# Hybrid linear-attention block on 8 cores: the order of key sums, key norms, gate bias and gate product in the projection stage

**Trace summary.** The page is one execution under the profiler, slowest core; times in us unless marked ns, Lnnn a source line. Parts: engine busy times, 40 slices in busy tenths (PEclk is TensorE's granted clock), DMA queues, the critical chain, the costliest instruction groups (busy, mean ns, idle before and its releaser), DMA issues. The chain is left out here.

```text
span 1085.8 us, 19222 instructions; the slowest of 8 cores (1071.4 to 1085.8 us)
## 1 busy us (share of the span) xinstructions
PE 1009.6 (93%) x7350; PEld 895.6 (82%) x7350; DVE 654.9 (60%) x1356; ACT 505.4 (47%) x1094; POOL 299.3 (28%) x386
## 2 busy tenths in 40 slices
PE   3698999999999999999888989999999999999996
PEld 0397989989898998988777978877887489999995
DVE  1586566575756657435788767766585354444444
ACT  1545344252534425146636878585522354444442
POOL 0161514314151431204215825785520000000000
PEclk9989899998989899898999989999998898888898
DMA  9934352625345261638744543121065514444430
GB/s 279 331 97 131 105 181 74 195 57 187 91 153 178 76 195 57 216 115 268 201 121 134 172 123 99 59 60 59 27 208 165 184 41 176 173 175 175 174 136 40
DMA packets 56109, 154.41 MB, mean 142 GB/s; under 512 B 6705, under 2 KB 34129, under 8 KB 47698
## 3 DMA queue, kind: packets, MB, share of 16 engines
q1 hardware_dynamic: 56018, 153.18, 44.1%
HBM read 123.92 MB, written 29.25 MB: 141 GB/s over the span
## 5 line engine op out<-in xcount | busy, mean ns | idle before, releaser
L520 PE MATMUL acc<-h_hi_r,first_r 128*128 128x256 f32 x640 | 121.1, 289 | 6.5 <-DVE h_lo_r L809 6.0
L684 ACT ACTIVATE ytmp<-ytmp 128x512 f32<-128x512 f32 x38 | 24.1, 634 | 194.8 <-DVE ytmp L890 194.7
L520 PEld LDWEIGHTS acc<-h_hi_r,first_r 128*128 128x128 f32 x640 | 103.3, 197 | 6.9 <-DVE h_lo_r L809 6.1
L529 PE MATMUL acc<-w_hi_r,h_hi_r 128*128 128x512 f32 (+1 forms) x296 | 106.6, 360 | 0.0
L529 PE MATMUL acc<-w_hi_r,h_lo_r 128*128 128x512 f32 (+1 forms) x296 | 104.4, 353 | 0.0
L529 PE MATMUL acc<-w_lo_r,h_hi_r 128*128 128x512 f32 (+1 forms) x296 | 104.3, 352 | 0.0
L2799 PE MATMUL ga<-h_hi,gu_hi 128*128 128x256 f32 x352 | 102.4, 291 | 0.7 <-DVE h_lo_r L2957 0.7
L2799 PE MATMUL ga<-h_hi,first_r 128*128 128x256 f32 x352 | 102.4, 291 | 0.0
L2799 PE MATMUL ga<-h_lo_r,gu_hi 128*128 128x256 f32 x352 | 102.4, 291 | 0.0
L520 PE MATMUL acc<-h_hi_r,w_lo_r 128*128 128x256 f32 x320 | 96.7, 302 | 0.0
L520 PE MATMUL acc<-h_lo_r,w_hi_r 128*128 128x256 f32 x320 | 96.6, 302 | 0.0
(11 more groups left out here) (392 smaller groups left out, 2574.2 us busy)
## 6 DMA issues: line engine op xcount, KB each, us to landing
records<-recb SPq DMA_DIRECT2D x9, 2832.0 KB, 14.8
first<-w_gate_up SPq DMA_DIRECT2D x22, 1024.0 KB, 7.5
mod_w<-w_mod_rest SPq DMA_DIRECT2D x128, 128.0 KB, 2.2
wd<-w_down SPq DMA_DIRECT2D x22, 512.0 KB, 5.1
w_lo<-w_piece SPq DMA_DIRECT2D x4, 2048.0 KB, 13.8
xt<-x_chain_t SPq DMA_DIRECT2D x7, 1024.0 KB, 6.7
rin_even<-records SPq DMA_DIRECT2D x12, 512.0 KB, 3.9
first<-records SPq DMA_DIRECT2D x22, 256.0 KB, 5.1
```

Of the source, the lines that this page charges most:

```text
L520: mm = pe.matmul(a[:, c * BT:(c + 1) * BT], w[:, k, at], h[:, k, :], start=k == 0 and n == 0, stop=k == KD - 1 and n == 2)
L529: mm = pe.matmul(a[:, 0:GROUP_COLS[g]], h[:, k, tok], w[:, k, :], start=k == 0 and n == 0, stop=k == KD - 1 and n == 2)
L684: act.activation(y, y, ACT.Silu).then_inc(silu_done, 1)
```

**Starting point.**

| | before |
|---|---|
| time, median of 2 runs | 1086.07 us (1084.63 to 1087.51) |
| the profiled execution's own time | 1087.66 us |
| its span, slowest core (core 2) | 1085.8 us |
| spans of the 8 cores | 1071.4 to 1085.8 us |
| mean granted TensorE clock, core 2 | 0.941 |
| TensorE busy | 1009.6 us (93%) |
| VectorE busy | 654.9 us (60%) |
| ScalarE busy | 505.4 us (47%) |
| GpSimd busy | 299.3 us (28%) |

**Reference program.**

```python
def project_side(h, n_rows, w_in, conv_w, a_log, dt_bias, gla_w2, gla_b):
    p = (h @ w_in).astype(jnp.float32)
    aq, ak, av, az, abeta, aa, bq, bk, bv, bg, blr = jnp.split(p, points, axis=-1)
    qkv = jax.nn.silu(centred_conv_rows(jnp.concatenate([aq, ak, av], axis=-1), conv_w, n_rows))
    aq, ak, av = jnp.split(qkv, 3, axis=-1)
    beta = jax.nn.sigmoid(abeta)
    g = -jnp.exp(a_log) * jax.nn.softplus(aa + dt_bias)
    gk = jnp.einsum('blnr,nrk->nblk', blr, gla_w2)
    gk = jax.nn.log_sigmoid(gk + gla_b) / GLA_NORMALIZER
    return {'a_q': l2norm(aq) * A_DK ** -0.5, 'a_k': l2norm(ak), 'a_v': av, 'a_beta': beta, 'a_g': g, 'a_z': az,
            'b_q': bq * B_DK ** -0.5, 'b_k': bk, 'b_v': bv, 'b_gk': gk, 'b_g': bg}

def l2norm(t):
    return t * lax.rsqrt(jnp.sum(t * t, axis=-1, keepdims=True) + EPS)
```

**Patch.** TensorE: the two key sums of squares come ahead of the transpose of the narrow columns (LR); in blocks 1 to 7 the gate product G comes behind job B1. ScalarE: both key norms come ahead of the first two pieces of the next h; the eviction of B1 comes ahead of the gate's functions in blocks 1 to 7. VectorE: the gate bias is added in each narrow step straight from the PSUM bank, not afterwards from the copy; both narrow steps come ahead of the scaling of the next x.

```diff
--- before.py
+++ after.py
@@ -354,7 +354,7 @@
         turn_bank = lambda b, n: PT[TURN_SEQ.index((b, n)) % 2]
         slot = lambda b: b - 1
 
-        gates_before = lambda b: 6 * b + min(max(b - 1, 0), SLOTS)
+        gates_before = lambda b: 5 * b + min(max(b - 1, 0), SLOTS)
 
         def sum_channels(eng, b):
 
@@ -572,13 +572,13 @@
                 if b == OWN:
                     job(b, "BKT")
 
+                l2_sums(b, "K0")
+                l2_sums(b, "K1")
                 turn_free(b, "LR")
                 pe.wait_ge(narrow_done, s_no(b, "S1"))
                 for i in range(TB):
                     mm = pe.transpose(turn_bank(b, "LR")[0:32, i * P:(i + 1) * P], small[:, i, 16:48], ident)
                 mm.then_inc(turn_full, 1)
-                l2_sums(b, "K0")
-                l2_sums(b, "K1")
                 pe.wait_ge(silu_done, conv_no(b, "V1"))
                 turn(b, "VT0", values(0))
                 job(b, "B0")
@@ -594,13 +594,13 @@
                         turn_free(b, f"G{i}")
                         pe.matmul(turn_bank(b, f"G{i}")[:, :], blrT[:, i * P:(i + 1) * P], w2[:, :], start=True, stop=True).then_inc(turn_full, 1)
                 else:
+                    job(b, "B1")
                     turn_free(b, "G")
                     pe.wait_ge(w2_done, 2 * b)
                     for i in range(TB):
                         mm = pe.matmul(turn_bank(b, "G")[:, 256 * i:256 * i + 256], blrT[:, i * P:(i + 1) * P], w2sel[:, b % 2, :],
                                        start=True, stop=True)
                     mm.then_inc(turn_full, 1)
-                    job(b, "B1")
                 turn(b, "KT1", keys(1))
                 if b == OWN:
                     job(b, "Q0")
@@ -724,19 +724,16 @@
                 if b == OWN:
                     split_w(4)
                     by_channel(b, "BKT", E_BK, 1.0)
+                norm(b, "K0")
+                norm(b, "K1")
                 if b < OWN:
                     form_h(b + 1, 0)
-                norm(b, "K0")
-                if b < OWN:
                     form_h(b + 1, 2)
-                norm(b, "K1")
-                if b < OWN:
                     split_h(b + 1)
                 act.wait_ge(turn_full, turn_no(b, "VT0"))
                 act.activation(recb[:, 0, R_V:R_V + 512], turn_bank(b, "VT0")[:, :], ACT.Copy).then_inc(turn_act, 1)
 
                 act.wait_ge(narrow_done, s_no(b, "S1"))
-                act.wait_ge(gate_v, gates_before(b) + 1)
                 act.activation(gate[:, 0, :, :], small[:, :, 0:8], ACT.Exp, scale=-1.0).then_inc(gate_a, 1)
                 act.activation(gate[:, 2, :, :], gate[:, 1, :, :], ACT.Abs).then_inc(gate_a, 1)
                 act.wait_ge(gate_a, 4 * b + 2)
@@ -744,6 +741,9 @@
                 act.wait_ge(gate_a, 4 * b + 3)
                 act.activation(gate[:, 2, :, :], gate[:, 2, :, :], ACT.Ln, bias=1.0).then_inc(gate_a, 1)
                 to_rec(b, "B0", recb[:, 0, R_BV:R_BV + 512])
+
+                if b not in (0, OWN):
+                    to_rec(b, "B1", recb[:, 1, R_BV:R_BV + 512])
 
                 for name in [n for n in turns(b) if n[0] == "G"]:
                     n0 = sum(1 for _, n in TURN_SEQ[:turn_no(b, name) - 1] if n[0] == "G")
@@ -758,7 +758,8 @@
                     act.activation(gks[:, :], gks[:, :], ACT.Exp, scale=-1.0).then_inc(gk_ln, 1)
                     act.wait_ge(gk_ln, 2 * n0 + 2)
                     act.activation(gks[:, :], gks[:, :], ACT.Ln, bias=1.0).then_inc(gk_a, 1)
-                to_rec(b, "B1", recb[:, 1, R_BV:R_BV + 512])
+                if b in (0, OWN):
+                    to_rec(b, "B1", recb[:, 1, R_BV:R_BV + 512])
                 act.wait_ge(turn_full, turn_no(b, "KT1"))
                 act.activation(recb[:, 1, R_KTOK:R_KTOK + 512], turn_bank(b, "KT1")[:, :], ACT.Copy).then_inc(turn_act, 1)
             split_w(5)
@@ -940,19 +941,16 @@
 
                         dve.wait_ge(turn_full, turn_no(b - 1, "LR"))
                         dve.wait_ge(gate_a, 4 * b)
-                    dve.tensor_copy(small[:, i, :], acc(b, f"S{i}")[:, 256:304]).then_inc(narrow_done, 1)
-
-                narrow(0)
-                if b == 0:
-                    narrow(1)
+                    dve.tensor_copy(small[:, i, :], acc(b, f"S{i}")[:, 256:304])
+                    ins = dve.tensor_tensor(gate[:, 1, i, :], acc(b, f"S{i}")[:, 264:272], dtb[:, :], ALU.add)
+                    ins.then_inc(narrow_done, 1)
+
+                for i in range(TB):
+                    narrow(i)
                 if b < OWN:
                     scale_x(b + 1)
-                if b:
-                    narrow(1)
                 if b == OWN:
                     rest_w(4)
-                dve.wait_ge(narrow_done, 2 * b + 2)
-                dve.tensor_tensor(gate[:, 1, :, :], small[:, :, 8:16], rows(dtb[:, :], TB), ALU.add).then_inc(gate_v, 1)
                 dve.wait_ge(turn_full, turn_no(b, "LR"))
                 dve.tensor_copy(blrT[0:32, :], turn_bank(b, "LR")[0:32, 0:BT]).then_inc(turn_dve, 1)
                 if b < OWN:
@@ -980,13 +978,13 @@
                 by_dir = lambda ap: ap.rearrange("p t (d n) -> p t d n", d=2)
                 dve.wait_ge(gate_a, 4 * b + 1)
                 dve.tensor_scalar(gate[:, 0, :, :], gate[:, 0, :, :], 1.0, None, ALU.add).then_inc(gate_v, 1)
+                dve.wait_ge(gate_v, g0 + 1)
+                dve.reciprocal(gate[:, 0, :, :], gate[:, 0, :, :]).then_inc(gate_v, 1)
                 dve.wait_ge(gate_v, g0 + 2)
-                dve.reciprocal(gate[:, 0, :, :], gate[:, 0, :, :]).then_inc(gate_v, 1)
-                dve.wait_ge(gate_v, g0 + 3)
                 dve.tensor_scalar(pairs(0), by_dir(gate[:, 0, :, :]), -1.0, None, ALU.mult).then_inc(gate_v, 1)
                 dve.wait_ge(gate_a, 4 * b + 4)
                 dve.scalar_tensor_tensor(out=gate[:, 1, :, :], in0=gate[:, 1, :, :], scalar=0.0, in1=gate[:, 2, :, :], op0=ALU.max, op1=ALU.add).then_inc(gate_v, 1)
-                dve.wait_ge(gate_v, g0 + 5)
+                dve.wait_ge(gate_v, g0 + 4)
                 for i in range(TB):
                     ins = dve.tensor_tensor(pairs(4)[:, i], gate[:, 1, i, :].rearrange("p (d n) -> p d n", d=2),
                                             nega[:, :].rearrange("p (d n) -> p d n", d=2), ALU.mult)
@@ -994,7 +992,7 @@
                 if b < OWN:
                     add_mods(2)
                 if chain:
-                    dve.wait_ge(gate_v, g0 + 6)
+                    dve.wait_ge(gate_v, g0 + 5)
 
                     dve.copy_predicated(recb[:, :, R_GT:R_GT + 8], rows(sel[:, SEL_DIR + slot(b):SEL_DIR + slot(b) + 1].broadcast_to([P, 8]), TB),
                                         recb[:, :, R_GT + 8:R_GT + 16]).then_inc(gate_v, 1)
```

**Estimate beforehand.** TensorE was taken as the limit in the projection stage, so only its idle time could be won: 7 times 0.6 us plus 8 times 0.2 us, about 5.5 us, giving 1081 us, range 1076 to 1087.

**Effect.** New time over old: 0.9963, so close to no change.

The changed kernel takes 0.9963 of the time before, 95% interval 0.9949 to 0.9977: a gain of 4.0 us (2.5 to 5.5) of 1086. Medians are 1083.08 us against 1086.23 us of the kernel before in the same series. The ratio leaves out one of 19 times before (1159 us) and two of 20 after (1145 and 1148 us, in which one die had a granted clock of about 0.84); the medians include them.

The account below looks back on a forecast made before the run.

Parts of the forecast that it names:

- The bound: Projection stage, nine blocks: TensorE is the limit, busy 47.2 of 48 us; only its idle time can be won.
- The gate product behind the second values (job B1): Blocks 1 to 7: B1, about 6 us, covers the gate product's wait for VectorE wholly; 0.6 us each.
- The key sums ahead of the narrow turn: Narrow turn: 1 us of matmuls covers copy and bias; TensorE arrives 0.5 us earlier, then waits some 0.3 us.
- The sum and the shares: Projection stage: 7 times 0.6 us plus 8 times 0.2 us, about 5.5 us or 0.5%.
- How many blocks: Projection stage: the gate product's gain counted in 7 blocks, the narrow turn's in 8.
- The second term: Narrow turn: a gain of 0.2 us in each of 8 blocks.
- The norms: ScalarE, second narrow eviction to copy of turned values: norms before or after the h pieces leave this sum alone.
- The strongest way to the slow side: Later x scaling and norms push h split and value copy; TensorE loses 1 us more per block than saved; about 1091 us.
- The bias: VectorE: the bias add of 1.63 us falls away, but its scaling of x starts 2 us later.
- The granted clock: Steady stretch of the projection stage: granted clock read as 0.94; no term of the sum given to it.

Follow-up runs that it names:

- values' copy first: The changed kernel with ScalarE's copy of the turned values VT0 moved ahead of the next h's four pieces and split; 0.9934 (0.9851 to 1.0017) of the time before.

**Why the prediction was right, and where its steps were off.**

The forecast was 1081 us, 5 us less than before, as the idle time of TensorE at two places of the projection: 0.6 us in seven blocks at the gate product and 0.2 us in eight at the narrow turn. The kernel took 0.9963 (0.9949 to 0.9977) of the time before, 4.0 us less. The main cause is shown: in each of seven blocks the distances between TensorE's jobs around the short turns (a turn is a short transpose or product between two jobs) fell from 5.46 to 4.87 us, 0.59 us, 4.1 us in all, and the jobs themselves kept their length (a B job spans 5.34 us before and 5.32 after). The range of the forecast, 1076 to 1087, held the time before as well, so lying inside it says little; the steps are judged by the traces.

- **The bound.** That only TensorE's idle time in this stage can be won was right. In a steady 48 us it was busy 47.22 us before and 47.78 after.
- **The gate product behind the second values (job B1).** Forecast 0.6 us a block. Moved alone, it gives 0.46: the product no longer waits for VectorE, but its weight loads stall 0.36 us in the new place. It was expected to hurt no one, and it did not: its functions on ScalarE end at 289.3 us in the block read, and that engine's next work starts at 296.5.
- **The key sums ahead of the narrow turn.** The forecast was that they win 0.5 us, of which a wait of 0.3 us at the next key turn gives most back. The gap won is 0.54 us (2.19 to 1.65) and the give-back 0.41, so 0.13 is left and not 0.2. The mechanism was seen rightly: ScalarE copies the turned values behind the next h, and TensorE now arrives first. With that copy moved ahead of the h work the distance around the key turn fell from 1.43 to 1.02 us and the block won 1.00 us over before. No run moved the key sums alone; the gap was 1.65 in every kernel that had them and VectorE's two narrow steps early, with the bias from PSUM or from the copy.
- **The sum and the shares.** The terms of the forecast add up to 4.2 + 1.6 = 5.8 us, written as about 5.5; both were too large. In the order in which they were counted, the gate product first and the key sums on top, they measure 0.46 and 0.13 us a block, the 0.59 of the traces. They are not what each part is worth alone: with the gate product put back, 0.54 us a block still stood at best and 0.38 on average, not 0.2. The parts alone come to 0.84 to 1.00 us and together they give 0.59, because the wait for ScalarE's copy lay inside the gate product's wait for VectorE and became visible when that was gone.
- **How many blocks.** The second term was counted eight times. In seven blocks 0.59 us are already the whole gain, and block 0 shows none that stands out from its other waits.
- **The norms.** The forecast said that ScalarE's key norms before or after its pieces of the next h leave the sum of its work alone. This step was wrong. With the norms between the pieces and all else as changed, the kernel took 1.0081 (1.003 to 1.0133) of the time before: ScalarE idles 1.58 us in each block for VectorE's scaling of x, and the key turn waits 1.89 us. VectorE's scaling of x moved behind both narrow steps, and it has no slack for ScalarE's first h piece, though the forecast gave it slack until the next block; the norms stand in front to fill just that time. The strongest way to the slow side in the forecast, a late scaling of x that delays the values' copy, is thus real, and the move of the norms is what keeps it away.
- **The bias.** That the 1.6 us of VectorE do not lie on the path was right: with the bias added from the copy again, behind the scaling, the kernel took 0.9953 of the time before, and its add took 0.16 us. The long add was waiting, not work. Before, it ran from 276.56 to 278.19 us while GpSimd's scaling of x ended at 278.15, and in all 64 blocks with such a scaling it ended within 0.04 us of it; in the last block, which has no such scaling, the same add took 0.17 us; an add half as large (128x8) from PSUM took 0.16 us at 273.85, in the middle of GpSimd's scaling (272.46 to 274.85). The Trainium skill, "SBUF — State Buffer", section "SBUF: two separate sides", says that VectorE with two SBUF inputs and GpSimd lock a shared pair of ports for a whole instruction. The traces agree, with 1.63 us for two SBUF inputs beside GpSimd's work, 0.163 for the same add once that has ended, and 0.16 for the 128x8 add beside it with one input from PSUM.
- **The granted clock.** It did not take the gain back. On core 2 of the two profiled executions each steady block has a stretch of some 15 us at 0.81 in both kernels (the rest at 1.00), and the block's period fell by 0.63 us on core 2, about what the distances say. The forecast gave the clock no term, and needed none.

**What to carry to other kernels.**

When two waits of an engine start at the same point, the shorter hides in the longer: look for what the next wait will be before adding up gaps, count each gap on top of the others and not alone, and move the releaser of the hidden one too (here one copy on ScalarE, worth another 0.41 us a block in the trace). When work is reordered on one engine, follow each of its results to the engine that takes it first; a piece that had slack in the old order may need another engine's order changed with it. Where a chip's times scatter by a per cent, the distances between the starts of the bound engine's jobs still measure tenths of a microsecond.

**What the runs showed of the hardware.**

- A gap of 2 us on TensorE can cost more than itself: in the kernel with the norms between the h pieces such a gap of 1.9 us was followed in 25 of 56 blocks by a stretch at the lower granted clock (4 us with a mean of 0.65 in the block read), and the job behind took 6.6 to 7.0 us instead of 5.3. Gaps of 0.4 us did not do this in the steady blocks of the kernel before, and on the same chip the kernel without this gap (values' copy first) had no such job in its 56.
- The same kernel before took some 1059 to 1079 us on one chip, where runs of related kernels had a granted clock of 1.00 in the projection stage, 1086 us in the main series with 0.94 there, and 1099 us in the last. A single time on another chip says nothing about a change of 0.4%.
- A 128x16 add on VectorE took 1.63 us where GpSimd was scaling x in SBUF, ten times its 0.163 us; it ended when GpSimd's instruction did.
